# Key and value products row block by row block, on the first half of the tokens

**Trace summary.** How to read it: one execution, slowest core, us unless ns; L and a number is a source line. 1 busy time by engine, 2 the same in 40 slices (tenths; PEclk the granted TensorE clock), 3 DMA queues, 4 the chain that set the end, 5 groups by cost and what they waited for, 6 DMA issues and landing times. The chain is left out here.

```text
span 246.4 us, 3445 instructions; the slowest of 8 cores (245.6 to 246.4 us)
## 1 busy us (share of the span) xinstructions
PE 238.6 (97%) x1320; PEld 191.3 (78%) x1320; DVE 212.1 (86%) x202; ACT 184.5 (75%) x201; POOL 7.0 (3%) x22
## 2 busy tenths in 40 slices
PE   7999999999999999999999999999999999999990
PEld 6888878877777878778778767888888888888870
DVE  3598589677999999999999989999999869569773
ACT  4778597658999998778657657998785686396913
POOL 0000210320000000000000000000000000000000
PEclk9999999999999999999999999999999999999997
DMA  6999999999999999999999999999999999999302
GB/s 149 310 348 314 347 332 347 340 334 327 310 335 350 319 346 334 348 338 350 343 336 342 347 350 331 311 340 306 352 344 338 343 354 335 350 344 329 142 0 85
DMA packets 12975, 77.02 MB, mean 313 GB/s; under 512 B 1568, under 2 KB 1824, under 8 KB 4256
## 3 DMA queue, kind: packets, MB, share of 16 engines
q1 hardware_dynamic: 12672, 76.48, 92.5%
q10 hardware_dynamic: 288, 0.34, 0.4%
HBM read 76.28 MB, written 0.52 MB: 312 GB/s over the span
## 5 line engine op out<-in xcount | busy, mean ns | idle before, releaser
L981 DVE TENSOR_TENSOR w_lo<-w_raw,w_hi 128x2048 fp32r<-128x2048 f32 (+2 forms) x74 | 156.5, 2147 | 13.9 <-ACT w_hi L718 9.3
L718 ACT ACTIVATE w_hi<-w_raw 128x2048 fp32r<-128x2048 f32 (+1 forms) x72 | 129.4, 1845 | 13.4 <-DMA w_raw<-in_w_stream 9.7
L373 PE MATMUL proj_ps<-w_hi,a_hi 128*128 128x512 f32 x160 | 45.1, 403 | 0.0
L373 PE MATMUL proj_ps<-w_lo,a_hi 128*128 128x512 f32 x160 | 43.1, 391 | 0.0
L373 PE MATMUL proj_ps<-w_hi,a_lo 128*128 128x512 f32 x160 | 43.1, 391 | 0.0
L373 PEld LDWEIGHTS proj_ps<-w_lo,a_hi 128*128 128x128 f32 x160 | 29.9, 188 | 7.1 <-DVE w_lo L981 0.8
L373 PEld LDWEIGHTS proj_ps<-w_hi,a_lo 128*128 128x128 f32 x160 | 29.9, 188 | 6.6 <-DVE a_lo L993 0.2
L373 PEld LDWEIGHTS proj_ps<-w_hi,a_hi 128*128 128x128 f32 x160 | 28.5, 188 | 7.3 <-issue 1.7
L393 PE MATMUL sum_ps<-w_hi,b_hi 128*128 128x512 f32 x44 | 17.2, 391 | 0.0
L393 PE MATMUL sum_ps<-w_hi,b_lo 128*128 128x512 f32 x44 | 17.1, 389 | 0.0
L393 PE MATMUL sum_ps<-w_lo,b_hi 128*128 128x512 f32 x44 | 12.2, 389 | 0.0
(11 more groups left out here) (166 smaller groups left out, 275.0 us busy)
## 6 DMA issues: line engine op xcount, KB each, us to landing
w_raw<-in_w_stream SPq DMA_DIRECT2D x68, 1024.0 KB, 19.6
w_raw<-in_w_stream SPq DMA_DIRECT2D x12, 256.0 KB, 7.8
h_f<-in_xt_own SPq DMA_DIRECT2D x2, 256.0 KB, 4.1
hp_f<-in_xt_prev SPq DMA_DIRECT2D x2, 256.0 KB, 7.5
u_t<-in_g_final SPq DMA_DIRECT2D x1, 512.0 KB, 20.6
out_tokens<-x SPq DMA_DIRECT2D x1, 256.0 KB, 2.5
out_tokens<-x ACTq DMA_DIRECT2D x1, 256.0 KB, 3.0
masks<-in_masks SPq DMA_DIRECT2D x1, 128.0 KB, 29.7
```

What stands on the lines that cost most here:

```text
L373: last = nc.tensor.matmul(out, st[:, k, :], weights[meets_low][:, cols(k)], start=(k == 0 and j == 0), stop=(k == KT - 1 and j == len(pass ...
L718: nc.scalar.activation(w_hi[i % HI_SLOTS][:, part], w_raw[i % RAW_SLOTS][:, part], ACT.Copy).then_inc(w_hi_ready, step)
L981: V.tensor_tensor(lo, raw, hi.bitcast(F32), ALU.subtract).then_inc(w_lo_ready, end - first)
```

**Timings so far.**

| What | Value |
|---|---|
| Time, median of 3 runs | 249.62 us (248.73 to 249.7) |
| The profiled execution's own time | 248.26 us |
| Its span on the slowest core | 246.4 us |
| TensorE (PE) busy | 238.6 us (97%) |
| VectorE (DVE) busy | 212.1 us (86%) |
| ScalarE (ACT) busy | 184.5 us (75%) |
| Weight queue, share of the 16 DMA engines | 92.5% |
| Read from HBM | 76.28 MB |

**Task.**

```python
def reference(x, g_mix, w_in, conv_w, attn_sinks, w_conv_out, w_attn_out, w_o,
              g_ffn, w_gate_up, w_down, g_final):
...
        h = rms_norm(x, g_mix[l])
        proj = jnp.einsum('bsd,dn->bsn', h, w_in[l])
        cb, cc, cx, q, k, v, gate_c, gate_a = jnp.split(proj, SPLIT_POINTS, axis=-1)

        conv_y = cb * causal_depthwise_conv(cc * cx, conv_w[l])
        conv_out = jnp.einsum('bsc,cd->bsd', conv_y, w_conv_out[l])
...
        attn = sliding_window_sink_attention(q, k, v, attn_sinks[l])
        attn_out = jnp.einsum('bsc,cd->bsd', attn, w_attn_out[l])

        merged = jax.nn.sigmoid(gate_c) * conv_out + jax.nn.sigmoid(gate_a) * attn_out
        x = x + jnp.einsum('bsd,de->bse', merged, w_o[l])

        h = rms_norm(x, g_ffn[l])
        gu = jnp.einsum('bsd,df->bsf', h, w_gate_up[l])
        g_act, up = gu[..., :D_FF], gu[..., D_FF:]
        x = x + jnp.einsum('bsf,fd->bsd', jax.nn.silu(g_act) * up, w_down[l])
    return rms_norm(x, g_final)
```

**Modification.** The queue takes the first half of the previous tokens ahead of the second half of the own tokens. The kv products go by row block, own tokens and previous tokens in turn, where they went by halves of the tokens before. There are 12 warm-ups ahead of the first product, 4 behind the own product of row block 0 and 3 behind the other one: 19 for 24. They write `wide_ps` and read `a_hi`. The second half of the tokens is transposed in the middle of cc0, together with the second halo half of cc0, which stood ahead of cc0. Both halo halves of cx0 and the sums of squares stand ahead of cx0, and the turn of the keys goes from the middle of cx0 to that of q0. ScalarE and VectorE follow in their order. Cut to its core:

```diff
-WARM_UP = 24
+WARM_UPS = (12, 4, 3)
...
             load_turned(h_f, xt_own_d, 0, xt_loaded)
             load_weights(0, (0,))
+            load_turned(hp_f, xt_prev_d, 0, xt_prev_loaded)
+            load_weights(0, range(1, 4))
             load_turned(h_f, xt_own_d, 1, xt_loaded)
-            load_weights(0, range(1, 4))
-            load_turned(hp_f, xt_prev_d, 0, xt_prev_loaded)
-            load_weights(0, range(4, 8))
+            load_weights(0, (4,))
             load_turned(hp_f, xt_prev_d, 1, xt_prev_loaded)
+            load_weights(0, range(5, 8))
             load_weights(1)
...
-            for n in range(WARM_UP):
-                last = nc.tensor.matmul(sum_ps[:, 0:N], b_hi[:, 0, :], b_hi[:, 0:4, :], start=True, stop=True)
-                if n == 6:
-                    turn_tokens(0)
-                if n == 16:
-                    turn_tokens(1)
-            last.then_inc(warmed_up, 1)
+            def warm_up(count):
+                for _ in range(count):
+                    last = nc.tensor.matmul(wide_ps[:, 0:N], a_hi[:, 0, :], a_hi[:, 0:4, :], start=True, stop=True)
+                return last
 
             def own_bank(name):
                 return proj(name), OWN, ()
...
             def keys_and_values():
                 hi, lo = w_hi[0], w_lo[0]
-                for half in range(2):
-                    for own, t_hi, t_lo, name in ((1, x_hi, x_lo, "x"), (0, b_hi, b_lo, "prev")):
-                        pe.wait_ge(split_hi, SPLIT[f"{name}{half}"])
-                        for k in range(4 * half, 4 * half + 4):
-                            pe.wait_ge(w_hi_ready, k + 1)
-                            nc.tensor.matmul(kv_ps[own], t_hi[:, k, :], hi[:, cols(k)], start=(k == 0), stop=False)
-                            if k % 4 == 0:
-                                pe.wait_ge(split_lo, SPLIT[f"{name}{half}"])
-                            nc.tensor.matmul(kv_ps[own], t_lo[:, k, :], hi[:, cols(k)], start=False, stop=False)
-                            pe.wait_ge(w_lo_ready, k + 1)
-                            last = nc.tensor.matmul(kv_ps[own], t_hi[:, k, :], lo[:, cols(k)], start=False,
-                                                    stop=(k == KT - 1))
+
+                def step(k, own):
+                    t_hi, t_lo, name = (x_hi, x_lo, "x") if own else (b_hi, b_lo, "prev")
+                    if k % 4 == 0:
+                        pe.wait_ge(split_hi, SPLIT[f"{name}{k // 4}"])
+                    if own:
+                        pe.wait_ge(w_hi_ready, k + 1)
+                    nc.tensor.matmul(kv_ps[own], t_hi[:, k, :], hi[:, cols(k)], start=(k == 0), stop=False)
+                    if k % 4 == 0:
+                        pe.wait_ge(split_lo, SPLIT[f"{name}{k // 4}"])
+                    nc.tensor.matmul(kv_ps[own], t_lo[:, k, :], hi[:, cols(k)], start=False, stop=False)
+                    if own:
+                        pe.wait_ge(w_lo_ready, k + 1)
+                    return nc.tensor.matmul(kv_ps[own], t_hi[:, k, :], lo[:, cols(k)], start=False, stop=(k == KT - 1))
+
+                step(0, 1)
+                warm_up(WARM_UPS[1])
+                step(0, 0)
+                warm_up(WARM_UPS[2]).then_inc(warmed_up, 1)
+                for k in range(1, KT):
+                    step(k, 1)
+                    last = step(k, 0)
                 last.then_inc(chunk_done, 1)
 
+            warm_up(WARM_UPS[0])
+            turn_tokens(0)
             keys_and_values()
...
             halo_half("cc0", 0)
-            halo_half("cc0", 1)
-
-            def squares_and_halo():
-                sum_squares()
-                pe.wait_ge(x_ready, 2)
-                halo_half("cx0", 0)
-
-            own_k8("cc0", ready=("h0",), between=squares_and_halo)
+
+            def tokens_and_halo():
+                turn_tokens(1)
+                halo_half("cc0", 1)
+
+            own_k8("cc0", ready=("h0",), between=tokens_and_halo)
+            pe.wait_ge(x_ready, 2)
+            halo_half("cx0", 0)
             halo_half("cx0", 1)
-
+            sum_squares()
 
             def turn_keys():
                 pe.wait_ge(rope_step, 8)
...
                     pe.wait_ge(k_t_ready, 1)
                 turn(f"q{half}", quarters(q, half))
 
-            own_k8("cx0", between=turn_keys)
+            own_k8("cx0")
 
             def score(g):
                 pe.wait_ge(k_t_ready, 1)
...
             pe.wait_ge(cc_read, 1)
-            own_k8("q0", between=lambda: turn_halo(0))
+
+            def turn_keys_and_halo():
+                turn_keys()
+                turn_halo(0)
+
+            own_k8("q0", between=turn_keys_and_halo)
             pe.wait_ge(u_ready, 1)
...
             def split_h(half):
+
+                act.wait_ge(warmed_up, 1)
                 act.wait_ge(gained, half + 1)
...
             split_x(0)
             act.wait_ge(first_table_loaded, 16)
             scale_kv(0)
+            split_prev(0)
+            for row in range(1, 4):
+                scale_kv(row)
             split_x(1)
+            scale_kv(4)
+            split_prev(1)
+            for row in range(5, 8):
+                scale_kv(row)
 
             def leave_tokens(half):
                 act.wait_ge(turned, TURN[f"x_{half}"])
                 copy(x[:, cols(half)], turn_ps[half][:].rearrange("p k t -> p (k t)"), x_ready)
 
-            leave_tokens(0)
-            for row in range(1, 4):
-                scale_kv(row)
-            split_prev(0)
-            for row in range(4, 8):
-                scale_kv(row)
-            split_prev(1)
-            leave_tokens(1)
             split_h(0)
             split_h(1)
+            split_high(1, 0, 4)
             square_first(0, h_f)
+            split_high(1, 4)
             square_first(1, hp_f)
-
-            split_high(1)
+            leave_tokens(0)
+            leave_tokens(1)
+            split_high(2)
             act.wait_ge(mean_ready, 1)
...
-            split_high(2)
...
-            V.memset(b_hi[:, 0:4, :].bitcast(F32), 0.0).then_inc(setup_done, 1)
+            V.memset(a_hi[:, 0:4, :].bitcast(F32), 0.0).then_inc(setup_done, 1)
...
             low_x(0)
             low_kv(0)
-            low_x(1)
+            low_prev(0)
             for k in range(1, 4):
                 low_kv(k)
-            low_prev(0)
-            for k in range(4, 8):
-                low_kv(k)
+            low_x(1)
+            low_kv(4)
             low_prev(1)
-            for half in range(2):
-                gain_first(h_g, h_f, half, xt_loaded)
+            low_kv(5)
+            gain_first(h_g, h_f, 0, xt_loaded)
+            low_kv(6)
+            low_kv(7)
+            gain_first(h_g, h_f, 1, xt_loaded)
             dve.wait_ge(setup_done, 3)
             V.tensor_tensor(halo[:, :, 0:HALO_TOKENS], hp_f[:, :, P - HALO_TOKENS:P],
                             gain[:, 0:KT].unsqueeze(2).to_broadcast([P, KT, HALO_TOKENS]), ALU.mult).then_inc(halo_ready, 1)
             for half in range(2):
                 low_h(half)
-            for which in range(2):
+
+            def sum_first(which):
                 dve.wait_ge(first_squared, which + 1)
                 for n, width in enumerate((N, N // 2, N // 4)):
                     if n:
...
                     s = token_squares[which]
                     V.tensor_tensor(s[:, 0:width], s[:, 0:width], s[:, width:2 * width], ALU.add
                                     ).then_inc(square_sums, 1)
+
+            split_low(1, 0, 4)
+            sum_first(0)
+            split_low(1, 4, 8)
+            sum_first(1)
             dve.wait_ge(square_sums, 6)
             pairs = (P // HALO_TOKENS, HALO_TOKENS)
             V.tensor_copy(token_squares[1][:, P:2 * P].rearrange("p (j t) -> p j t", t=HALO_TOKENS),
                           token_squares[1][:, P - HALO_TOKENS:P].unsqueeze(1).to_broadcast([P, *pairs])
                           ).then_inc(square_sums, 1)
-            split_low(1, 0, 4)
-            split_low(1, 4, 8)
+            split_low(2, 0, 4)
             dve.wait_ge(rms_ready, 2)
             reciprocals(0, 3)
             dve.wait_ge(rstd_ready, 1)
             V.tensor_scalar(half_rstd[:, 0:1], rstd[:, 0:1], 0.5, None, ALU.mult).then_inc(setup_done, 1)
-            split_low(2, 0, 4)
```

More of the change, by code:

```diff
@@ L77 @@
 TURN = {name: i + 1 for i, name in enumerate(TURNS)}
-SPLITS = ["x0", "x1", "prev0", "prev1", "h0", "h1", "y0", "y1", "attn0", "attn1", "merged0", "merged1", "h2_0", "h2_1"]
+SPLITS = ["x0", "prev0", "x1", "prev1", "h0", "h1", "y0", "y1", "attn0", "attn1", "merged0", "merged1", "h2_0", "h2_1"]
 SPLITS += [f"act{p}" for p in range(PAIRS)]
@@ L734, in split_prev @@
             def split_prev(half):
-                act.wait_ge(warmed_up, 1)
                 act.wait_ge(xt_prev_loaded[half], 16)
```

**Forecast.** TensorE was taken to bound the kernel where the change acts. Five fewer warm-ups save 1.1 us, waits in cc0 cost 0.6 us: net 0.5 us off 249.6 us gives 249.1 us, range 247.8 to 250.4 us.

**Effect.** Change in run time: +0.55%.

The changed kernel takes 250.13 us (median of 22 runs) beside 249.27 us of the kernel before in the same session. In 5 of the 22 runs of the kernel before, and in 1 of the changed one's, the chip was in a slower state (267 to 271 us); without them the ratio is 1.0055, with a 95% interval of 1.0042 to 1.0069: slower by 0.55%, about 1.4 us. The profiled execution took 249.74 us, its span 247.9 us (246.4 us before).

A forecast was written before the change was run, and what follows sets the result against it.

The forecast's parts named there:

- The gain ahead of cc0: Up to the end of kv: five warm-ups fewer save 1.1 us; kv products end near 20.2 us.
- The waits in cc0: TensorE waits for VectorE's low weights in both halves of cc0, about 0.5 us each; 0.6 us taken for both.
- Everything else that TensorE does is only moved: Second token transposes (about 0.4 us) go into cc0, the turn of the keys into q0; no cost counted.
- The way to slower that the prediction named: Earlier kv products: six matmuls more at the opening's slow pace, 1.5 us, plus full cc0 waits: about 251.0 us.
- The weight stream does not help or stop this: Whole kernel: weights arrive at one rate, last bytes about 15 us before the end, so they do not limit.

**Why the prediction was wrong.**

**The main cause.** The changed kernel is slower since TensorE stands for 1.56 us before the turn (transpose) of the keys, from 40.43 to 41.99 us, and the keys come late from GpSimd. GpSimd starts its eight small instructions on the keys, which turn them by position (the rope), 5.4 us later than before. The sums of squares, on which they hang, stood in the middle of cc0 and now come behind all of cc0 and the halo work of cx0. So GpSimd meets VectorE's splits of cx0 and q0; VectorE had stood idle beside the rope before. Three instructions of 0.25 to 0.32 us then take 1.45, 2.30 and 2.33 us, and the whole 7.59 us for 2.38 us. With zeros written in place of the two low halves, so that VectorE still runs beside the first four of the eight but reads no SBUF, the eight instructions took 2.40 us from the same late start, the wait was gone, and the ratio to the kernel before fell from 1.0055 to 1.0008. With VectorE's split of q0's first half held back until the rope was done, the rope ended at 38.0 us for 41.9 us.

The Trainium skill, SBUF — State Buffer, section "Who interferes with whom", states this as a rule: a VectorE instruction with two SBUF inputs contends with a GpSimd instruction that reads SBUF, and whichever starts first keeps the other out for its whole length. The traces agree on both sides: 2.30 us for 0.25 us on GpSimd behind a split, and, with the split of q0 held back, 2.75 us for 2.29 us on VectorE, begun 0.13 us behind a GpSimd instruction of 0.74 us. By the same section an instruction with at most one SBUF input does not contend outside the two-port modes; the memset of 1.76 us that wrote the zeros agrees: four GpSimd instructions ran inside it in 0.24 to 0.33 us each.

**The gain ahead of cc0** was called as 21.79 to 20.2 us for the start of the halo work, by five warm-ups of 0.23 us less and transposes moved behind. It came at 19.77 us, 0.4 us better. The warm-ups shrank by 1.4 us and not by 1.1 us, as those of the opening start up to 0.45 us apart (0.48 us in the prediction, which divided a length that counts the last matmul to its modelled end), and the first transposes took 0.35 us for 0.71 us. The first kv product came 3.8 us earlier, for about 3. The slow pace of the opening did not spread: the products behind the seven later warm-ups start 0.23 us apart. What slows the opening is open; the granted clock reads 1.00 there in both kernels.

**The waits in cc0** were seen, as VectorE's low halves now stand behind one halo half each, and were worked out at about 0.5 us each, but then only 0.6 us was taken for both, "as some of it hides". Nothing hid: 0.59 + 0.60 = 1.19 us. With the second halo half alone put back ahead of cc0 both went, and the ratio fell to 1.0027. This term was put at half its size, the smaller of the two errors.

**"Everything else that TensorE does is only moved"** is the step that failed. The prediction gave the turn of the keys no price in its new place. Its time hangs on a chain (sums of squares, norm, copies of the keys, GpSimd's rope, turn), and the change moved the head of the chain by 5.0 us (27.28 to 32.30 us for ScalarE's root) and its end, GpSimd's last instruction on the keys, by 10.6 us (31.34 to 41.94 us). With the rope at its old 2.4 us the keys would have been ready at 36.7 us, 3.7 us ahead of TensorE, so the length of the rope had to be read against what VectorE does in that stretch. The sum then closes: -2.02 us at the start of the halo work of cc0, +1.19 us for the waits in cc0, and +1.56 us for the keys are +0.73 us. What is left to the +1.28 us by which the scores and the last sums start later in the changed kernel, 0.55 us, is about the length of the transposes of the tokens' second half (0.53 us), which were moved from ahead of that start to behind it. The prediction had -1.1 + 0.6 = -0.5 us, and nothing for the keys.

**The way to slower that the prediction named**, six of the earlier kv products at the slow pace of the opening together with the full waits in cc0 (251.0 us), is not what happened: of the products only the first was slow, by 0.1 us. The full waits came. That the measured 250.13 us still lies inside the stated range of 247.8 to 250.4 us is luck: the term that cost most had no place in the sum.

**"The weight stream does not help or stop this"** holds for the change as made: TensorE in the changed kernel shows no wait for weights. It does not hold for a larger gain. With both costs taken out (zeros for the two low halves, the halo half put back), TensorE came to the halo work of cc1 0.8 to 2.0 us earlier than in the kernel before, but three of eight cores then stood 0.80 to 1.83 us for its weights, and the ratio was 0.9980, half a microsecond. That the last bytes land 15 us before the end says nothing of the stretch at 47 us.

**What to carry to other kernels.**

Before an operation is moved, follow the chain that feeds it to every engine, and look what VectorE does beside each GpSimd instruction on it: a GpSimd instruction of 0.3 us took as long as the VectorE split of 2.29 us, with two inputs in SBUF, that it met. Long instructions of small shape on GpSimd, and more busy time for the same instructions (12.2 us for 7.0 us), are the sign to look for, and the trace of the kernel before held it already: 1.26 us for a GpSimd instruction on the queries whose twin took 0.61 us. A wait removed by moving only its reader may come back on the next one: with the turn of the keys moved behind q0 the kernel was 2.1% slower than the one before.

**What was not expected of the hardware.**

The hold-up appears as the instruction's own length and not as idle time ahead of it, so GpSimd looks busy while it stands. With the turn of the keys moved behind q0, TensorE waited 2.9 us before the turn of the queries. On four of eight cores the granted clock then went from 1.00 to 0.50, on core 1 for six microseconds, and four products took 2.08 us for 1.20 us; on two cores with the same wait it stayed at 1.00. The waits of 1.56 us left the clock at 1.00 on all cores. The cores of one chip differ in when their weights land: on one chip core 1 waited 1.1 to 1.2 us near 204 us in one execution each of two kernels, and on another chip core 6 waited 1.83 us at 49 us, where five of its neighbours waited 0.2 us or less. Why a core's weights come late is open.
